# Two attention stages: values' evacuation and row maxima placed earlier, a third operand buffer in another region

### Which function is being tuned?

```python
def fox_block(q, k, v, f_q, f_k, mask):          # layer 0
    logits = einsum('bqhd,bkhd->bhqk', q, k) * FOX_SCALE
    logits = where(mask, logits + decay(f_q, f_k), NEG)
    return einsum('bhqk,bkhd->bqhd', softmax(logits), v)

def mla_block(q_nope, q_rope, k_nope, k_rope, v, mask):   # layer 1
    logits = (einsum('bqhn,bkhn->bhqk', q_nope, k_nope)
              + einsum('bqhr,bkr->bhqk', q_rope, k_rope)) * MLA_SCALE
    return einsum('bhqk,bkhv->bqhv', softmax(where(mask, logits, NEG)), v)

x = x + attention(rmsnorm(x)) @ w_o
x = x + square(relu(rmsnorm(x) @ w_up)) @ w_down
```

### What was edited?

In both attentions TensorE multiplies the remaining parts 1 to 3 of the values ahead of tile two's scores, and ScalarE and VectorE evacuate them ahead of tile two's exponential and of its turned group. In the second attention VectorE takes each tile's maximum ahead of the low parts that are due in the same place, and ScalarE its exponentials three and four ahead of the turned groups. In the first attention the third operand place moves to the end of the raw weights' region, so head two's load waits for the last projection weight's low part rather than for the last projection; the output projection's last three weight pieces, which share that region, load after head 14's scores, with a semaphore of their own.

```diff
@@ -108,10 +108,10 @@
-        kh.append(at("kh2", [P, KEYS], F32R, R_G))
-        kl.append(at("kl2", [P, KEYS], F32R, R_G + 3392))
-        qh.append(at("qh2", [P, T], F32R, R_G + 6784))
-        ql.append(at("ql2", [P, T], F32R, R_G + 9152))
+        kh.append(at("kh2", [P, KEYS], F32R, R_RAW + 21248))
+        kl.append(at("kl2", [P, KEYS], F32R, R_RAW + 24640))
+        qh.append(at("qh2", [P, T], F32R, R_RAW + 28032))
+        ql.append(at("ql2", [P, T], F32R, R_RAW + 30400))
...
@@ -557,9 +558,12 @@
             def load_wo(layer):
-                sp.wait_ge(lo_done, KVD0 if layer == 0 else W_END)
+                if layer == 1:
+                    sp.wait_ge(lo_done, W_END)
                 for m in range(KD):
-                    sp.dma_start(wo_raw(m), wo_src(layer, m)).then_inc(wo_in, 16)
+                    if layer == 0 and m == 5:
+                        sp.wait_ge(s_ps, 5 * (HEADS - 1))
+                    sp.dma_start(wo_raw(m), wo_src(layer, m)).then_inc(wo_in[m // 5], 16)

...
@@ -635,6 +639,9 @@
+                if j == 5:
+                    sp.wait_ge(lo_done, KVD0)
+                    fox_head(2, key_slot(2))
...
@@ -642,11 +649,8 @@
                 sp.wait_ge(qt_out[i], 64 * len(range(i, PAIRS, 3)))
-            for h in range(2, HEADS):
-                if h == 2:
-                    sp.wait_ge(half_used, KVD0)
-                else:
-                    sp.wait_ge(s_ps, 5 * (h - 2))
+            for h in range(3, HEADS):
+                sp.wait_ge(s_ps, 5 * (h - 2))
                 fox_head(h, key_slot(h))
                 if h % 2 == 0 and h >= 4:
                     sp.wait_ge(v_split, h // 2 - 1)
...
@@ -956,7 +960,7 @@
-                act.wait_ge(wo_in, 128 * (layer + 1))
+                act.wait_ge(wo_in[m // 5], (48 if m // 5 else 80) * (layer + 1))
...
@@ -1105,6 +1109,8 @@
                         exp(h, c, u)
                         if last and u == 0:
                             wo_high(layer, 0)
+                    if not (isinstance(h, int) and h < 2):
+                        out(h - 2, c, pair - 1)
                     exp(h, c, 2)
                     if first:
                         query_hi(PAIRS - 1)
@@ -1112,8 +1118,6 @@
                         exp(h, c, 4)
                         return
                     turned(h, 2)
-                    if not (isinstance(h, int) and h < 2):
-                        out(h - 2, c, pair - 1)
                     exp(h, c, 3)
                     turned(h, 3)
                     turned(h, 4)
@@ -1122,23 +1126,28 @@

                 def mla_step(h, c, pair, first=False, last=False):

-                    for u in range(3):
+                    for u in range(2):
                         if not first:
                             turned(h, u)
-                        if u == 2 and not (isinstance(h, int) and h < 2):
-                            out(h - 2, c, pair - 1)
+                        exp(h, c, u)
                         if not last:
                             qk(h, u, 1 - c)
-                        exp(h, c, u)
-                        if last and u == 0:
+                        elif u == 0:
                             wo_high(layer, 0)
+                    if not (isinstance(h, int) and h < 2):
+                        out(h - 2, c, pair - 1)
+                    exp(h, c, 2)
+                    if not first:
+                        turned(h, 2)
+                    if not last:
+                        qk(h, 2, 1 - c)
+                    exp(h, c, 3)
                     if not first:
                         turned(h, 3)
                         turned(h, 4)
-                    exp(h, c, 3)
+                    exp(h, c, 4)
                     if not first:
                         turned(h, 5)
-                    exp(h, c, 4)

                 step = mla_step if layer else fox_step
                 for k in range(3 * layer):
...
@@ -1601,40 +1610,38 @@
                     turned(h, 5)

                 def mla_step(h, c, pair, first=False, last=False):
-                    if not first:
-                        turned(h, 0)
+
                     row_max(h, 0)
                     if not first:
                         recip(h - 1, 4)
+                        turned(h, 0)
                     if not last:
                         qk(h, 0, 1 - c)
+                    row_max(h, 1)
+                    recip(h, 0)
                     if not first:
                         turned(h, 1)
-                    row_max(h, 1)
-                    recip(h, 0)
                     if not last:
                         qk(h, 1, 1 - c)
+                    row_max(h, 2)
+                    recip(h, 1)
+                    if not (isinstance(h, int) and h < 2):
+                        out(h - 2, c, pair - 1)
                     if not first:
                         turned(h, 2)
-                    row_max(h, 2)
-                    if not (isinstance(h, int) and h < 2):
-                        out(h - 2, c, pair - 1)
-                    recip(h, 1)
                     if not last:
                         qk(h, 2, 1 - c)
+                    row_max(h, 3)
+                    recip(h, 2)
                     if last:
                         wo_low(layer, 0)
-                    row_max(h, 3)
                     if not first:
                         turned(h, 3)
+                        turned(h, 4)
                     row_max(h, 4)
-                    if not first:
-                        turned(h, 4)
-                    recip(h, 2)
+                    recip(h, 3)
                     if not first:
                         turned(h, 5)
-                    recip(h, 3)
-

                 def clear_prob():

@@ -2267,15 +2274,15 @@
                     p_turn(h, c, 0)
                     pe.wait_ge(kq_in[key_slot(h)], 80 * (h // 3) + 80)
                     scores(h, c, 0)
+                    if second:
+                        rest(h, 1, pair - 1, 1 - nat, c)
                     p_turn(h, c, 1)
                     scores(h, c, 1)
+                    if second:
+                        rest(h, 2, pair - 1, 1 - nat, c)
+                        rest(h, 3, pair - 1, 1 - nat, c)
                     scores(h, c, 2)
-                    if second:
-                        rest(h, 1, pair - 1, 1 - nat, c)
-                        rest(h, 2, pair - 1, 1 - nat, c)
                     p_turn(h, c, 2)
-                    if second:
-                        rest(h, 3, pair - 1, 1 - nat, c)
                     scores(h, c, 3)
                     p_turn(h, c, 3)
                     p_turn(h, c, 4)
@@ -2289,24 +2296,41 @@


                     second = not (isinstance(h, int) and h < 2)
-                    for u in range(5):
-                        if not first and u < 4:
-                            p_turn(h, c, u)
-                            if u == 3:
-                                p_turn(h, c, 4)
-                        if u == 0:
-                            pe.wait_ge(g_lo, qk_split(h) + G0)
-                        scores(h, c, u)
-                        if u < 3 and not last:
-                            if u == 0 and c == 1:
-                                pe.wait_ge(nat_qk[1 - nat], turn * 80 + 80)
-                            prep(h, u, 1 - c, 1 - nat if c else nat)
-                        if second and u < 2:
-                            for part in ((1, 2), (3,))[u]:
-                                rest(h, part, pair - 1, 1 - nat, c)
-                        if u == 4 and not first:
-                            p_turn(h, c, 5)
-                            weighted_v(h - 1, 0, p_split(layer, h, 1) + G0, pair if c else pair - 1, nat if c else 1 - nat, 1 - c)
+
+                    def next_operands(g):
+
+                        if last:
+                            return
+                        if g == 0 and c == 1:
+                            pe.wait_ge(nat_qk[1 - nat], turn * 80 + 80)
+                        prep(h, g, 1 - c, 1 - nat if c else nat)
+
+                    if not first:
+                        p_turn(h, c, 0)
+                    pe.wait_ge(g_lo, qk_split(h) + G0)
+                    scores(h, c, 0)
+                    next_operands(0)
+                    if second:
+                        rest(h, 1, pair - 1, 1 - nat, c)
+                    if not first:
+                        p_turn(h, c, 1)
+                    scores(h, c, 1)
+                    next_operands(1)
+                    if second:
+                        rest(h, 2, pair - 1, 1 - nat, c)
+                        rest(h, 3, pair - 1, 1 - nat, c)
+                    scores(h, c, 2)
+                    if not first:
+                        p_turn(h, c, 2)
+                    next_operands(2)
+                    scores(h, c, 3)
+                    if not first:
+                        p_turn(h, c, 3)
+                        p_turn(h, c, 4)
+                    scores(h, c, 4)
```

(9 more changed lines are left out.)

### What did one profiled run look like?

The page is one execution under the profiler, slowest core; times in us unless marked ns, Lnnn a source line. Parts: engine busy times, 40 slices in busy tenths (PEclk is TensorE's granted clock), DMA queues, the critical chain, the costliest instruction groups (busy, mean ns, idle before and its releaser), DMA issues.

```text
span 1603.9 us, 29786 instructions
## 1 busy us (share of the span) xinstructions
PE 1496.2 (93%) x10389; PEld 1427.0 (89%) x10389; DVE 1082.1 (67%) x1969; ACT 734.5 (46%) x1510; POOL 423.2 (26%) x430
## 2 busy tenths in 40 slices
PE   8999968879899999999987997999889999999997
PEld 6788967879899999999987786888888999999997
DVE  5223356666988778777673156887598878778775
ACT  5233147664443433433352435888444433434434
POOL 0000057653422213222000003666243212212200
PEclk9999988899999999999998998999899999999998
DMA  8257666451231321322221537220012321331311
GB/s 291 91 151 200 161 167 166 141 134 37 70 106 53 105 100 57 105 76 81 101 83 46 182 126 198 76 70 20 27 53 80 105 96 61 105 105 52 105 53 59
DMA packets 129720, 164.18 MB, mean 102 GB/s; under 512 B 11936, under 2 KB 98912, under 8 KB 129648
## 3 DMA queue, kind: packets, MB, share of 16 engines
q1 hardware_dynamic: 129648, 163.23, 32.8%
HBM read 132.52 MB, written 30.68 MB: 102 GB/s over the span
## 4 chain that ended last, share of the span: by engine, by line
PE 63%; issue 10%; DVE 7%; ACT 6%; DMA 2%; SPq 1%; POOL 0%; ACTq 0%; DVEq 0%; POOLq 0%
PE ps L2373 25%; PE ps L2404 20%; PE ps L1959 9%; PE ps L2125 2%; PE ps L2194 2%; ACT pth L1081 1%; PE ps L2238 1%; ACT prob L1071 1%; PE ps L2240 1%; DVE nmx L1537 1%; SPq L562 1%; DVE ptl L1553 1%; ACT sq L1096 1%; DVE wul L1685 1%; ACT oh L1093 1%
## 5 line engine op out<-in xcount | busy, mean ns | idle before, releaser
L1783 DVE TENSOR_TENSOR xT<-xT,ps 128x592 f32<-128x592 f32 (+1 forms) x256 | 194.9, 762 | 53.7 <-PE ps L2373 52.0
L801 POOL TENSOR_TENSOR prob<-prob,rs 128x144 f32<-128x144 f32 (+4 forms) x160 | 118.6, 753 | 289.5 <-DVE rs L1543 288.9
L2404 PE MATMUL ps<-bh,wuh 128*128 128x296 f32 (+1 forms) x512 | 153.7, 300 | 8.6 <-DVE wul L1685 5.0
L2404 PE MATMUL ps<-bl,wuh 128*128 128x296 f32 (+1 forms) x512 | 153.4, 300 | 0.0
L2404 PE MATMUL ps<-bh,wul 128*128 128x296 f32 (+1 forms) x512 | 153.0, 299 | 0.0
L1553 DVE TENSOR_TENSOR ptl<-ps,pth 128x256 fp32r<-128x256 f32 (+2 forms) x192 | 95.0, 503 | 76.9 <-ACT pth L1081 75.8
L891 POOL TENSOR_TENSOR ssum<-raw 128x512 f32<-128x512 f32 x32 | 50.4, 1574 | 294.8 <-DMA raw<-in_w_up 292.3
L1071 ACT ACTIVATE prob<-ps,nmx 128x144 f32<-128x144 f32 (+4 forms) x160 | 86.2, 539 | 58.2 <-DVE nmx L1537 54.5
L2373 PE MATMUL ps<-hh,dn2h 128*128 128x296 f32 (+1 forms) x512 | 111.0, 298 | 0.0
L2373 PE MATMUL ps<-hl,dn2h 128*128 128x296 f32 (+1 forms) x512 | 110.2, 296 | 0.0
L2373 PE MATMUL ps<-hh,dn2l 128*128 128x296 f32 (+1 forms) x512 | 110.2, 296 | 0.0
(11 more groups left out here) (284 smaller groups left out, 4625.0 us busy)
## 6 DMA issues: line engine op xcount, KB each, us to landing
raw<-in_w_up SPq DMA_DIRECT2D x32, 1024.0 KB, 7.2
raw<-in_w_down SPq DMA_DIRECT2D x32, 1024.0 KB, 5.0
raw<-in_w_in_a SPq DMA_DIRECT2D x12, 1024.0 KB, 8.6
kh<-k_turned SPq DMA_DIRECT2D x32, 212.0 KB
k_turned<-kst SPq DMA_DIRECT2D x48, 128.0 KB, 2.5
kv_mla<-stn SPq DMA_DIRECT2D x24, 256.0 KB, 2.0
q_turned<-qst SPq DMA_DIRECT2D x32, 148.0 KB, 2.6
qh<-q_turned SPq DMA_DIRECT2D x16, 296.0 KB
```

What stands on the lines that cost most here:

```text
L801: g.tensor_tensor(prob[c][0:rows, off:off + n], prob[c][0:rows, off:off + n], rs[0:rows, u:u + 1].to_broadcast([rows, n]), ALU.mult).then_ ...
L1783: v.tensor_tensor(a, a, two_banks(2 + m % 2, n), ALU.add).then_inc(x_ready if last else acc_done, 1)
L2404: i = te.matmul(ps[:, bank, 0:h], w[:, k, :], x, start=(u not in (3, 4, 6) and k == 0 and p == 0), stop=(k == 3 and p == 2), skip_group_ch ...
```

### How long did it take before?

| | us |
|---|---|
| median of 3 runs | 1607.72 |
| lowest, highest | 1600.96, 1609.14 |
| profiled execution | 1605.67 |
| its span in the trace | 1603.9 |
| TensorE busy (share of the span) | 1496.2 (93%) |
| VectorE busy | 1082.1 (67%) |
| ScalarE busy | 734.5 (46%) |
| GpSimd busy | 423.2 (26%) |

### What was predicted before the run?

It took a chain between VectorE and ScalarE to pace the first attention, and TensorE to be near its own pace in the second. +7, -5 and +3 us sum to +5 us: 1612 us, from 1588 to 1630.

### Did it help?

Run time went up by 3.6%.

The changed kernel takes 1662.4 us (median of 4 runs, 1660.3 to 1667.1) against 1606.4 us before (4 runs): a ratio of 1.0357, with a 95% interval of 1.0334 to 1.0381. It is 56 us slower; 1612 us was forecast. Some executions of one kernel come out over 1.5% longer than its fastest, at a lower granted clock, and such a run is left out of the comparisons. The profiled execution has a span of 1661.9 us against 1603.9 us.

What follows compares the result with a forecast made beforehand.

Steps and rivals of the forecast that it cites:

- +3 us for the second attention: Second attention: maxima bring exponentials forward, but tile three's turned copy behind its exponential lengthens the next first turn's chain; estimated +3 us.
- +7 us for ScalarE's copies in the first attention: First attention: two copies of 0.66 us ahead of tile two's exponential delay the chain 0.5 us in 14 heads, +7 us.
- -5 us for a load wait there: First attention: the third operand place, free earlier, saves most of the one 5.8 us head's operand load wait, -5 us.
- Maxima ahead of low parts: Second attention: taking maxima before low parts brings exponentials forward; at best TensorE's 9.2 us of waits for exponentials go.
- the premise about TensorE: First attention: TensorE does not set the pace; 20 us stretches at clocks 0.99 and 0.84 hold 124 and 122 matmuls.
- The opposite case: Both attentions: TensorE's waits set the pace, 29.9 us less, 1578 us; faster by over 0.5% was given 0.29.

### Why was the prediction wrong?

**The main cause.** In the second attention ScalarE takes exponentials three and four ahead of turned groups three, four and five. ScalarE works its queue in order: in the trace after, group three was turned by 1050.6 us, and ScalarE stood idle for 1.49 us up to 1052.92 us because exponential three came first. So group three's high part now waits for exponential three, which waits for VectorE's maximum three, which stands behind two low parts; the next head's first turn needs the low part of group three, and the next head's first maximum stands behind the low part of group five. A head took 9.5 us before, with TensorE busy for 8.9 us of it, and 12.1 us after at granted clocks of 0.90 to 0.96. With those exponentials alone put back behind the turned groups, the second attention fell from 217.0 to 169.0 us (166.8 before the change) and the kernel from 1662.4 to 1612.0 us. With nothing but this order of ScalarE brought into the kernel before, it took 1632.3 instead of 1604.7 us, half of the loss. The other half needs this order and the rest of the stage's new order together. TensorE's order and the earlier evacuation are not what adds it, since the changed kernel with both undone took 1680.5 us in its one run; VectorE's order, or ScalarE's in tiles zero to two, is left, and no run took them alone.

**The step that failed: +3 us for the second attention.** The forecast added up +7 us for ScalarE's copies in the first attention, -5 us for a load wait there and +3 us for the second attention. The first attention came out 11.3 us longer, the second 50.2 us. For the second, the forecast named one half of the mechanism, tile three's turned copy behind its exponential and a longer chain to the next head's first turn, and gave it 3 us without working it out from a row. The other half it left out: with group five behind exponential four, the next head's first maximum comes later too. In the changed kernel, exponential four put back behind group five shortened the second attention by 22.5 us (217.0 to 194.5); exponential three put back behind groups three and four as well shortened it by another 25.5 us (to 169.0).

The size of the half that was named could have been read from the trace before: group three's high part began at 1047.98 us, exponential three at 1049.10 us, and ScalarE's next instruction at 1049.79 us. Put behind the exponential, the high part starts no sooner than that, 1.8 us later, and in 14 heads that is an estimated 25 us. That it meets the measured 25.5 us so closely is in part luck: at full clock a head with only exponential three still ahead took 10.9 to 11.0 us and one with both put back 9.5 to 9.7 us, some 1.4 us less, and the rest came from heads at a clock of 0.86. Those heads at full clock also show that the longer chain costs time without any loss of clock. A delay inside a chain that closes from head to head is paid in every head.

The price also stood in the first attention of the kernel before, whose step already had this order of ScalarE's and VectorE's last operations. There exponential three and the next head's first maximum were these:

```profile
264.83 0.70 ACT L1071 ACTIVATE prob<-ps,nmx 128x528 f32<-128x528 f32 x1
...
268.72 0.30 DVE L1537 TENSOR_REDUCE nmx<-ps 128x1 f32<-128x144 f32 x1
```

From the start of the one to the start of the other it took 3.9 us. In the second attention it took 2.3 us before (1049.10 to 1051.38) and 4.2 us after (1052.92 to 1057.12).

**Maxima ahead of low parts were credited with bringing exponentials forward.** TensorE's wait for exponentials did shrink, from 10.0 us (978 to 1140 us before) to 1.7 us (985 to 1201 us after). But 30.4 us of wait for low parts took its place. The wait had moved, and the stage was longer. For tile four the new order is the other way round: its maximum stood ahead of group four's low part before and stands behind it now.

**The clock was left out of the sum.** Before, heads of the second attention ran at a granted clock of 1.00. After, with about 2 us of TensorE's waits in a head, eight heads in a row ran at 0.74 to 0.77 and took 13.1 to 14.1 us instead of 12.0 to 12.1. That is 1.0 to 2.0 us a head, about 12 us of the 50. It is a consequence: with ScalarE's order put back the heads from the fourth on are at 1.00 again.

**The first attention: +7 us for the copies.** The forecast charged ScalarE's two copies of the values, moved ahead of tile two's exponential, with 0.5 us in each of 14 heads, and took it as given that TensorE does not pace this stage. The place of the copies was right, their size somewhat small: at or near full clock a head went from 8.7 to 9.0 us to 9.3 to 9.7 us, some 0.7 us. But over heads 3 to 14 the mean went from 9.1 to 10.6 us (109.4 and 126.7 us for 12 heads), +17 us. What failed is the premise about TensorE. It rested on two stretches of 20 us, at clocks of 0.99 and 0.84, that hold 124 and 122 matmul records. But the records of one head number from 51 to 66 for the same work, and counted by heads the stretches held 2.26 and 2.08. Already before, two heads at 0.77 and 0.75 took 10.4 us. In the new order scores one and two stand behind the remaining values, and over heads 3 to 14 VectorE's maxima waited 17.4 us for scores, against 0.6 us before. With the change in the first attention alone the kernel took 1612.3 us (1604.7 before); with the copies put back there it still took 1613.2 us (1605.6 before). In that last kernel the 16.7 us more over these heads are nearly all longer busy time of TensorE: 107.8 of 126.1 us, against 92.2 of 109.4 us before, at a granted clock of 0.78 instead of 0.90. How much of this is TensorE's order and how much a lower clock of other origin stays open: no run changed one without the other.

**The load wait: -5 us was about right.** TensorE's wait for head two's operands fell from 5.8 to 1.2 us. Heads one and two, of which the second waited for its load, took 25.8 us (207.4 to 233.2) before and 19.8 us (206.3 to 226.1) after: 6.0 us.

**The opposite case, that TensorE's waits set the pace and 29.9 us could be had, fell.** The 14.9 us wait for the values' evacuation disappeared and the first attention became longer. With the copies put back in the first attention that wait stood there again, 15.2 us of it, and the kernel's time was the same within 1 us (1613.2 against 1612.3). The Trainium skill, Perfetto Trace Analysis, Optimization Strategies, advises to work on the engines that block the critical path when the matmul engine is idle. The trace agrees with the words about the critical path: the evacuation that ended that wait did not set the stage's time.

### What carries over to other kernels?

Where two engines that work in order hand tiles to each other, lay out one period of that chain from the timeline, and ask of every operation that is moved whether it now stands between a result and what the next period needs. Such a delay counts once in each period, and the rows give it: start and length of what comes in between. A wait on a third engine is worth only what that chain leaves of it; a change that removes the wait can lengthen the chain.

### What did the runs show of the hardware?

TensorE's granted clock fell without any long pause. In the heads of the second attention no single wait of TensorE was longer than 1.7 us, and still whole heads ran at 0.74 to 0.77, a mixture of the two levels of 1.2 and 2.4 GHz, while the heads before the change, with one wait of 0.6 us in each, ran at 1.00. In the changed kernel with exponential four alone put back behind its turned group, heads of 10.9 us at 1.00 stand beside heads of 12.3 to 12.5 us at 0.86. The Trainium skill, TensorE: Matmul & The Clock Gate, Part 1, says that a throttled clock is the default state and that activity releases it; the trace agrees in so far as the clock came back to 1.00 in this stage when ScalarE's order was put back and heads took 9.5 us again, with TensorE busy for 8.8 us of them. What decides the clock of a head in between is not shown.
